# Earlier low halves of the first projection units, and another order of passes in the attention slots of a hybrid attention and mixture-of-experts layer

### Which function is being tuned?

```python
mod = (silu(c) @ w_mod + b_mod)              # sh_a, sc_a, g_a, sh_f, sc_f, g_f
u = x * (1 + sc_a) + sh_a
proj = u @ w_in                              # fq, fk, fv, fgate, fforget, sq, sk, sv
F = cumsum(log_sigmoid(fforget + b_forget))
o_fox = softmax_causal(fq @ fk.T / 8 + F_t - F_s) @ fv
z = sq @ sk.T / 8                            # stick-breaking, strictly causal
o_sb = exp(log_sigmoid(z) + sum_later(log_sigmoid(-z))) @ sv
o = concat(rms_norm(o_fox) * g * sigmoid(fgate), rms_norm(o_sb) * g)
x = layer_norm(alpha * x + (1 + g_a) * (o @ w_out))
u = x * (1 + sc_f) + sh_f
x = layer_norm(alpha * x + (1 + g_f) * moe(u))   # 16 experts, top 2 of the best group of 4
```

### What does the change do?

The low halves of units 0 to 3 are made in VectorE's list ahead of the forget-gate rows, instead of between the pieces of step 5. In an attention slot ScalarE squares the stick output behind the exponential of the wide part 1 instead of behind the second fox exponential, and its passes on the mean of the stick pair and on the high half of the fox pair go to the end of the slot. VectorE's `take_out` of the stick head and `out_scaled` of the fox pair go behind the third row maximum, and `turned` goes ahead of the pair's passes. TensorE makes the stick mean later. The fox pair's root mean square moves to the other of two tiles, so that the square of an even head no longer waits for the pair before.

```diff
--- before.py
+++ after.py
@@ -179,7 +179,7 @@
         ox = [[RA[:, (2 * kind + n) * T:(2 * kind + n + 1) * T] for n in range(2)] for kind in range(2)]
         sq_fox = [RA[:, (4 + n) * T:(5 + n) * T] for n in range(2)]
         sq_sb = RA[:, 6 * T:7 * T]
-        rstd_of = [sq_fox[0], sq_sb]
+        rstd_of = [sq_fox[1], sq_sb]
         mean_of = RA[:, 7 * T:7 * T + 320]
         mean_fox = [mean_of[:, 0:P], mean_of[:, HD:HD + P]]
         mean_sb = mean_of[:, 192:320]
@@ -783,7 +783,7 @@
             def square(kind, h):
                 rows, p = head_place(h)
                 act.wait_ge((S["fox_ready"], S["sb_freed"])[kind], h + 1)
-                if h >= 2:
+                if h >= 2 and (kind == 1 or h % 2 == 1):
                     act.wait_ge((S["fox_x"], S["sb_x"])[kind], h // 2)
                 if kind == 0:
                     act.activation(sq_fox[h % 2], ps[:, FOX_OUT, :], ACT.Square).then_inc(S["fox_sq"], 1)
@@ -831,8 +831,6 @@
                     mean_exp(0, pair)
                 prob_exp(h, 0)
                 prob_exp(h, 1)
-                if h:
-                    square(1, h - 1)
                 wout_high(h)
                 if h:
                     square(0, h - 1)
@@ -841,13 +839,15 @@
                     out_high(1, pair)
                 prob_exp(h, 2)
                 stick(h, 1)
+                if h:
+                    square(1, h - 1)
+                prob_exp(h, 3)
+                stick(h, 2)
                 if first:
                     mean_log(1, pair)
                     mean_exp(1, pair)
                 if second:
                     out_high(0, pair)
-                prob_exp(h, 3)
-                stick(h, 2)
             square(1, HEADS - 1)
             square(0, HEADS - 1)
             for kind in (1, 0):
@@ -1131,11 +1131,11 @@
                 fox_turn(h, 1)
                 fox_scores(h, 2)
                 stick_sums(h, 1)
-                if h >= 2 and h % 2 == 0:
-                    stick_mean(h // 2 - 1)
                 fox_scores(h, 3)
                 fox_turn(h, 2)
                 stick_sums(h, 2)
+                if h >= 2 and h % 2 == 0:
+                    stick_mean(h // 2 - 1)
                 fox_turn(h, 3)
                 if h >= 2 and h % 2 == 0:
                     fox_mean(h // 2 - 1)
@@ -1423,7 +1423,10 @@
             for n in range(2, WIN_PIECES):
 
                 g = (n - 5) // 2
-                turned = n % 2 == 1 and g in range(GATE)
+                turned = n % 2 == 1 and g in range(1, GATE)
+                if n == 4:
+                    for u in range(4):
+                        unit_low(u)
                 for k in range(2):
                     if turned:
                         unit_low(4 * g + k)
@@ -1520,24 +1523,24 @@
                 row_max(h, 1)
                 softplus(h, 1)
                 softplus(h, 2)
-                if second:
-                    out_scaled(0, pair)
-                if h:
-                    take_out(1, h - 1)
                 turned(h, 0)
                 turned(h, 1)
                 row_max(h, 2)
                 if h:
+                    take_out(1, h - 1)
+                if second:
+                    out_scaled(0, pair)
+                row_max(h, 3)
+                if h:
                     take_out(0, h - 1)
+                turned(h, 2)
                 if second:
                     out_low(1, pair)
-                row_max(h, 3)
-                turned(h, 2)
+                turned(h, 3)
                 if first:
                     out_scaled(1, pair)
                 if second:
                     out_low(0, pair)
-                turned(h, 3)
             take_out(1, HEADS - 1)
             take_out(0, HEADS - 1)
             for kind in (1, 0):
```

### What did one profiled run look like?

One profiled execution on the slowest core, in us unless ns is written; L12 is line 12 of the kernel. 1 busy time (PEld: TensorE's weight loads), 2 busy tenths in 40 slices (PEclk: granted clock), 3 DMA queues, 4 the chain that ended last, 5 costly groups with the idle time before them and its releaser, 6 DMA issues.

```text
span 1080.8 us, 12966 instructions
## 1 busy us (share of the span) xinstructions
PE 975.9 (90%) x4520; PEld 788.1 (73%) x4520; DVE 839.5 (78%) x742; ACT 576.7 (53%) x480; POOL 141.2 (13%) x168
## 2 busy tenths in 40 slices
PE   2577999999888994789999999999999999999975
PEld 2446888876666784578888888888888888888742
DVE  5677742547877356789989989999999999999866
ACT  0430222045655123367777777777777777777700
POOL 2301120022112342100000000000000000000012
PEclk9697999999989995799999999999999999999988
DMA  9887963364453514779999999999999999999615
GB/s 348 334 331 253 357 217 89 107 224 127 111 154 109 187 59 156 281 294 395 386 393 386 399 386 394 381 379 402 382 392 392 389 401 393 393 381 412 255 68 205
DMA packets 91260, 316.20 MB, mean 293 GB/s; under 512 B 7392, under 2 KB 7488, under 8 KB 91232
## 3 DMA queue, kind: packets, MB, share of 16 engines
q1 hardware_dynamic: 80144, 280.54, 69.4%
q0 software_dynamic: 7392, 25.80, 6.7%
q10 hardware_dynamic: 3696, 9.48, 2.2%
HBM read 290.08 MB, written 25.72 MB: 292 GB/s over the span
## 4 chain that ended last, share of the span: by engine, by line
PE 80%; DVE 9%; issue 3%; DMA 3%; ACT 3%; SPq 1%; POOL 0%; DVEq 0%; POOLq 0%; ACTq 0%
PE ps L972 70%; PE ps L1250 3%; DMA RAW_f<-in_w_mod_dram 2%; PE ps L986 1%; PE ps L1198 1%; PE ps L956 1%; DVE RAW_f L1465 1%; DVE RG_f L1342 1%; PE ps L1054 1%; DVE RE_f32r L1469 1%; PE ps L1026 1%; DVE RE_f32r L1470 1%; PE ps L1076 1%; ACT RAW_f L780 1%; DMA RAW_f<-expert_rows,dest 0%
## 5 line engine op out<-in xcount | busy, mean ns | idle before, releaser
L972 PE MATMUL ps<-SPLIT_f32r,RE_f32r 128*128 128x512 f32 x2576 | 614.5, 393 | 8.2 <-DVE RE_f32r L1734 8.2
L972 PEld LDWEIGHTS ps<-SPLIT_f32r,RE_f32r 128*128 128x128 f32 x2576 | 485.0, 189 | 109.1 <-issue 6.2
L1715 DVE TENSOR_TENSOR SPLIT_f32r<-RAW_f,SPLIT_f32r 128x2048 fp32r<-128x2048 f32 x204 | 464.3, 2290 | 51.2 <-ACT SPLIT_f32r L870 47.9
L870 ACT ACTIVATE SPLIT_f32r<-RAW_f 128x2048 fp32r<-128x2048 f32 x204 | 391.4, 1920 | 158.1 <-PE ps L972 158.1
L972 PE MATMUL ps<-RA_f32r,SPLIT_f32r 128*128 128x512 f32 x320 | 104.1, 405 | 15.9 <-DVE RQ_f32r L1417 12.2
L972 PEld LDWEIGHTS ps<-RA_f32r,SPLIT_f32r 128*128 128x128 f32 x320 | 62.7, 196 | 30.6 <-DVE SPLIT_f32r L1352 13.1
L697 ACT ACTIVATE SPLIT_f32r<-RAW_f 128x2048 fp32r<-128x2048 f32 x14 | 26.6, 1908 | 86.2 <-PE ps L972 47.6
L638 POOL COPY row_now<-row_idx 128x1 int32 (+1 forms) x17 | 7.9, 466 | 481.6 <-PE ps L1250 481.6
L972 PE MATMUL ps<-RE_f32r,SPLIT_f32r 128*128 128x512 f32 x160 | 64.4, 402 | 0.0
L1342 DVE SCALAR_TENSOR_TENSOR RG_f<-RAW_f,cond,RG_f 128x1024 f32<-128x1024 f32 x42 | 53.9, 1283 | 4.7 <-DMA RAW_f<-in_w_mod_dram 2.4
L1352 DVE TENSOR_TENSOR SPLIT_f32r<-RAW_f,SPLIT_f32r 128x2048 fp32r<-128x2048 f32 x12 | 27.5, 2290 | 27.5 <-ACT SPLIT_f32r L697 26.8
(11 more groups left out here) (244 smaller groups left out, 884.5 us busy)
## 6 DMA issues: line engine op xcount, KB each, us to landing
RAW_f<-in_w_gate_dram SPq DMA_DIRECT2D x68, 1024.0 KB, 7.2
RAW_f<-in_w_up_dram SPq DMA_DIRECT2D x68, 1024.0 KB, 7.5
RAW_f<-in_w_down_dram SPq DMA_DIRECT2D x68, 1024.0 KB, 7.1
RAW_f<-in_w_mod_dram SPq DMA_DIRECT2D x24, 1024.0 KB, 9.7
RAW_f<-in_w_in_dram SPq DMA_DIRECT2D x14, 1024.0 KB, 8.2
RQ_f32r<-qk_rows SPq DMA_DIRECT2D x40, 256.0 KB, 4.2
expert_rows<-RA_f ACTq DMA_DIRECT2D x18, 512.0 KB, 6.8
qk_rows<-RQ_f32r POOLq DMA_DIRECT2D x32, 256.0 KB, 6.0
```

The lines of the kernel that those rows point to most:

```text
L870: act.activation(split_piece(n0 % SPLIT_SLOTS, 0), raw_piece(n0 % RAW_SLOTS), ACT.Copy).then_inc(S["split_h"], 1)
L972: ins = pe.matmul(out, lhs[a], rhs[b], start=first and n == 0, stop=last and n == 2)
L1715: dve.tensor_tensor(split_piece(n0 % SPLIT_SLOTS, 1), raw_piece(n0 % RAW_SLOTS), as_f32(split_piece(n0 % SPLIT_SLOTS, 0)), ALU.subtract).t ...
```

### How fast was the old version?

| what | value |
|---|---|
| median of three runs (lowest to highest) | 1080.0 us (1077.34 to 1080.46) |
| the profiled execution | 1082.57 us, span 1080.8 us |
| busy over the span | TensorE 90%, VectorE 78%, ScalarE 53%, GpSimd 13% |
| 54 to 108 us | TensorE busy 41.76 of 54 us, granted clock 0.87; VectorE 40.25 |
| 108 to 135 us | TensorE busy 27.00 of 27 us, granted clock 1.00; VectorE 20.03 |
| 270 to 297 us | TensorE busy 23.30 of 27 us, granted clock 1.00; VectorE 23.49, ScalarE 17.31 |
| one modulation step (L1342; two to a piece) | 1283 ns |
| one low part of a `w_in` piece (L1352) | 2290 ns |

### What did the forecast say?

The prediction took VectorE to hold up TensorE in the projection and the attention slots. It took 11 us off for each, 1080 - 11 - 11 = 1058 us, range 1049 to 1068.

### What happened to the run time?

New time over old: 0.9868, so faster.

The changed kernel takes 1066.9 us (1066.02 to 1068.15 in four runs) against 1080.23 us: a ratio of 0.9868, 95% interval 0.9852 to 0.9883, so 13.3 us less by the medians. The forecast was 1058 us, with a range of 1049 to 1068.

The account below looks back on a forecast made before the run.

Parts of the forecast that it names:

- The pause of 12.2 us ahead of the second group's first piece goes.: Projection: TensorE's wait after the forget-gate products for unit 0's low half goes, so piece 2 starts at once, gaining 12.2 us.
- That piece ran at a low clock and gives 3.1 us more.: Projection: piece 2 took 13.96 us after the pause against 10.90 for the same 48 products late in the stage; 3.1 more.
- VectorE reaches the low half of unit 4 at about 101 us, TensorE wants it at about 98.3: 3 us come back, 11 are left.: Projection: after the forget-gate chain VectorE owes 15 us of passes before unit 4's low half; a 3 us stall leaves 11.
- The small stalls: Projection: small stalls expected after the 3 us stall ahead of unit 4's low half, leaving a gain of 11 us.
- ScalarE's 23.4 us of waiting for the stick output and VectorE's 7.7 us for the square of the fox output mostly go.: Attention slots: squaring the stick output behind the third exponential mostly removes ScalarE's 23.4 us and VectorE's 7.7 us of waits.
- A slot can shorten by no more than VectorE's idle time; 1.6 us in each of seven slots, 11 us.: Attention slots: VectorE is busy about 13 of 16 us, capping the gain; estimated 1.6 us in seven slots, 11 together.
- The strongest way to the other side: row maxima and exponentials wait for displaced passes.: Attention: third row maximum and last exponential wait 2 us a slot; projection gives back its stall; about 1084 us, slower 0.03.
- The 1084 us: Ending of the slower case: 2 us a slot of waits in attention and the projection's stall given back to VectorE's queue.
- What follows attention moves up whole.: After attention: everything that depends on its end starts earlier by the whole gain, with no further term in the sum.

### Why was the prediction right in direction and wrong in the attention slots?

The kernel became 13.3 us faster because TensorE's pause ahead of the second group went (with that part alone 1073.4 us against 1081.6) and because the slots became shorter (with that part alone 1076.5 against 1081.6). It did not become 22 us faster, as forecast, mainly for one cause: of 24.8 us that the two parts of the change can give (9.2 in the projection and, with GpSimd out of the way, 15.6 in attention, by the traces), 10.5 were lost to a collision between GpSimd's split of the output weights and VectorE's softplus splits, which the new order brought together. With GpSimd's pass cut to a sixteenth the changed kernel took 1056.7 us instead of 1066.9, while the same cut in the kernel before changed nothing (1081.5 against 1081.6).

- *The pause of 12.2 us ahead of the second group's first piece goes.* Right: TensorE runs from the forget-gate products straight into that piece.
- *That piece ran at a low clock and gives 3.1 us more.* Right: it now runs at full clock (granted 1.00). But the stall that comes back does the same to a later piece, on a smaller scale.
- *VectorE reaches the low half of unit 4 at about 101 us, TensorE wants it at about 98.3: 3 us come back, 11 are left.* The mechanism was right: VectorE reached it at 101.81 us, and TensorE paused 3.49 us. The size was off by 2 us, 9.2 in the trace. The small stalls for which the sum took 1.3 us off did not come, but after the pause the next piece took 12.77 us instead of 10.90, which the sum left out; the pause was 0.5 us longer than counted, and TensorE began the forget-gate products 0.5 us later than in the trace before.
- *ScalarE's 23.4 us of waiting for the stick output and VectorE's 7.7 us for the square of the fox output mostly go.* Right: 3.0 us are left of the first and nothing of the second (218 to 340 us).
- *A slot can shorten by no more than VectorE's idle time; 1.6 us in each of seven slots, 11 us.* This step failed. It held VectorE's busy time of 13 us per slot fixed. The two splits of form 128x512 went from 0.43 and 0.69 us to means of 1.34 and 1.50 us, 13.8 us in all, because ScalarE's copy of the output weights stood behind the wait that was taken away, and with that copy GpSimd's 2.4 us pass came about 4 us earlier in the slot. Attention gained 5.1 us. With GpSimd's pass cut it gained 15.6, so the estimate of 11 was also low in itself. There TensorE was busy 104.46 of the 106.50 us from 228.5 to 335 us, and VectorE 87.82, so the slot was then near TensorE's limit.
- *The strongest way to the other side: row maxima and exponentials wait for displaced passes.* The wait appeared (ScalarE waited 20.7 us for row maxima, 5.3 before), but not for that reason. Of the 20.7 us 19.6 were for the third row maximum, and the passes that the change moved back (the copy of the stick output, the scaling of the fox pair) stand behind that one; only the fourth comes after them. With the fourth maximum put ahead of them the kernel took 1068.4 us, no less, and with GpSimd's pass cut the wait fell to 10.1 us with VectorE's order unchanged. The 1084 us named there do not come out of its terms either: 2 us in each of seven slots, with nothing gained in the projection, make 1094.
- *What follows attention moves up whole.* Right: from the first product of the output projection to the end of the span it was 726.3 us before and 724.6 after, and between those two in six other variants.
- *1058 us, range 1049 to 1068.* The measured 1066.9 lies inside, at the upper end, 9 us from the centre, and that is owed to the width of the range: the collision that decided it was not among the steps. With ScalarE's copy moved to the end of the slot, and nothing left out, the kernel took 1058.1 us.

One part of attention's gain is the clock. In the trace of the kernel before TensorE ran at the lower of its two levels (granted 0.50, 1.2 GHz) from 233 to 236 us and from 315.8 to 320 us, the second time after pauses of 2.51 and 0.53 us. After the change the granted clock is 1.00 throughout attention. The starts of the first products for the fox pair's mean, two slots apart, show what such a stretch costs (chain of waits: start, length, what). Before:

```profile
267.42 1.72 PE ps L1076 x4
...
299.15 1.72 PE ps L1076 x4
...
332.76 1.72 PE ps L1076 x4
```

After:

```profile
257.41 1.72 PE ps L1076 x4
...
288.54 1.72 PE ps L1076 x4
...
319.67 1.72 PE ps L1076 x4
```

The second pair before, with the low clock in it, took 33.6 us against 31.7 for the first. The pairs at a granted clock of 1.00 throughout can be compared without the clock: 31.7 us before, 31.1 after the change, 27.6 with GpSimd's pass cut and 27.4 with it moved. So the new order was worth about 2 us a slot, and the collision took all but 0.3 us of it back. The unprofiled runs bear on this too: of the runs of the kernel before on one chip, 14 had a mean granted clock of 0.952 over the whole run and took 1081.0 to 1082.9 us, and four had 0.956 or 0.957 and took 1076.9 to 1077.7 us; the changed kernel had 0.961 or 0.962. Where in those runs the clock fell is not shown.

### What carries over to other kernels?

When a wait is taken out of an engine's list, follow what that engine releases behind it, also on engines off the critical path: here a copy that had nothing to do with the change released GpSimd about 4 us earlier in each slot. Before counting the idle time of VectorE as the gain, look at which of its passes read two operands from SBUF or make a copy within SBUF, and where GpSimd's passes will fall; put those over passes that read PSUM, as the run that took 1058.1 us instead of 1066.9 did. A pass that grew in mean duration between two traces with its shape unchanged is the sign, since such a block shows as busy time and not as a wait: here the cast went from 0.43 to 1.34 us in the mean, with its idle time before unchanged at 0.3 us.

### What did the runs show of the hardware?

A VectorE cast of 128x512 from SBUF to SBUF took 0.43 us alone and 2.26 us when it started 0.41 us into a 2.37 us GpSimd pass; a difference of two SBUF tensors took 0.69 us alone and up to 2.76 us. The long casts ended about 0.3 us after the GpSimd pass and the long differences about 0.5 us after it, less than either takes alone, so they look blocked and not slowed. A cast that had begun 0.12 us before the GpSimd pass kept its 0.43 us, and the GpSimd pass took 2.55 us instead of 2.37. Passes with an operand in PSUM kept their times under GpSimd passes of the same kind: the clamps at 1.76 us for three, a product of a PSUM and an SBUF operand at 0.69 us, begun 0.44 us into the GpSimd pass. This is the rule that the Trainium skill states on its page "SBUF — State Buffer", section "Who interferes with whom": VectorE and GpSimd share one pair of SBUF ports under an exclusive lock, which a VectorE pass contends for in a two-port mode or with two SBUF inputs while GpSimd reads SBUF, and not with at most one SBUF input outside those modes. The traces here agree: the difference with two SBUF inputs went from 0.69 to 2.76 us, and the passes with at most one kept their times, except for the cast. The cast takes 0.43 us for 128x512 where a copy of that size out of PSUM takes 0.69 us, which would fit a two-port mode; no run here shows its mode.

A pause of TensorE of 3.49 us in the projection was followed by a piece that took 12.77 us instead of 10.90 (granted clock 0.87 over it), and one of 12.24 us by a piece that took 13.96 us (granted 0.78). So these stalls cost more than their own length.
